# The last norm of a decoder layer: one root for each token tile, or one for each pair

**Trace summary.** How to read it: one execution, slowest core, us unless ns; L and a number is a source line. 1 busy time by engine, 2 the same in 40 slices (tenths; PEclk the granted TensorE clock), 3 DMA queues, 4 the chain that set the end, 5 groups by cost and what they waited for, 6 DMA issues and landing times.

```text
span 496.7 us, 7389 instructions
## 1 busy us (share of the span) xinstructions
PE 469.9 (95%) x2366; PEld 356.5 (72%) x2366; DVE 345.9 (70%) x744; ACT 277.8 (56%) x552; POOL 98.9 (20%) x141
## 2 busy tenths in 40 slices
PE   7798999999999999999999997899999999999990
PEld 7776676767777777777787886677777777777760
DVE  3847484747475754757643678888897798698795
ACT  4524545454536366865820444675976877678432
POOL 3020000000000000010200001416675555554100
PEclk9999999999999999999999999999999999999996
DMA  7159121212111111720000675897999999962534
GB/s 291 29 175 362 64 70 50 69 51 73 52 65 62 56 65 41 285 96 1 2 0 1 253 245 226 296 377 273 422 424 427 418 373 399 371 259 102 233 127 169
DMA packets 18388, 91.34 MB, mean 184 GB/s; under 512 B 6593, under 2 KB 6721, under 8 KB 13568
## 3 DMA queue, kind: packets, MB, share of 16 engines
q1 hardware_dynamic: 13552, 83.47, 44.2%
q0 software_dynamic: 4816, 7.61, 4.2%
HBM read 89.23 MB, written 15.73 MB: 211 GB/s over the span
## 4 chain that ended last, share of the span: by engine, by line
PE 69%; DVE 15%; DMA 5%; issue 5%; ACT 4%; SPq 0%; DVEq 0%; POOL 0%; ACTq 0%
PE bank L561 24%; PE bank L826 3%; PE bank L587 3%; PE bank L685 3%; PE bank L687 3%; PE bank L686 3%; PE bank L598 3%; PE bank L608 3%; PE bank L833 3%; PE bank L831 3%; PE bank L832 3%; PE bank L854 2%; PE bank L858 2%; PE bank L856 2%; DMA set<-w_expert 2%
## 5 line engine op out<-in xcount | busy, mean ns | idle before, releaser
L982 ACT ACTIVATE attn<-attn,neg_max 128x128 f32<-128x128 f32 (+3 forms) x48 | 26.6, 558 | 54.5 <-DVE neg_max L1290 54.5
L561 PE MATMUL bank<-hT_high,w_qv_high 128*128 128x512 f32 x128 | 52.1, 407 | 1.1 <-DVE hT_low L1257 0.7
L561 PE MATMUL bank<-hT_low,w_qv_high 128*128 128x512 f32 x128 | 50.2, 392 | 0.0
L561 PE MATMUL bank<-hT_high,w_qv_low 128*128 128x512 f32 x128 | 50.0, 390 | 0.0
L1580 DVE TENSOR_TENSOR set_low<-set,gu_high 128x1024 fp32r<-128x1024 f32 x36 | 43.0, 1221 | 5.0 <-ACT gu_high L1126 3.3
L478 POOL TENSOR_SCALAR_AFFINE_SELECT wide<-wide 128x128 f32<-128x128 f32 x8 | 4.0, 516 | 184.8 <-ACT wide L1053 184.8
L1126 ACT ACTIVATE gu_high<-set 128x1024 fp32r<-128x1024 f32 x36 | 36.8, 1059 | 6.2 <-DMA set<-w_expert 3.4
L831 PE MATMUL bank<-gu_high,xT_high 128*128 128x512 f32 x96 | 38.8, 404 | 0.0
L832 PE MATMUL bank<-gu_high,xT_low 128*128 128x512 f32 x96 | 37.4, 389 | 0.0
L1290 DVE CUSTOM_DVE_ANT_0 attn<-bank,attn 128x128 f32<-128x128 f32 (+3 forms) x48 | 21.9, 488 | 16.2 <-issue 15.6
L1359 DVE SCALAR_TENSOR_TENSOR x_rows<-bank,mix_root,x_rows 128x512 f32<-128x512 f32 x24 | 17.9, 750 | 18.2 <-PE bank L687 18.0
(11 more groups left out here) (274 smaller groups left out, 1209.4 us busy)
## 6 DMA issues: line engine op xcount, KB each, us to landing
set<-w_expert SPq DMA_DIRECT2D x12, 2048.0 KB, 26.7
w_raw<-w_qkv SPq DMA_DIRECT2D x24, 512.0 KB, 3.5
set<-w_expert SPq DMA_DIRECT2D x12, 1024.0 KB, 27.4
attn<-w_expert SPq DMA_DIRECT2D x4, 2048.0 KB, 26.4
mixer_w<-w_out SPq DMA_DIRECT2D x1, 4096.0 KB, 14.1
attn<-w_expert SPq DMA_DIRECT2D x4, 1024.0 KB, 21.5
set<-y_dram SPq DMA_DIRECT2D x4, 1024.0 KB, 8.5
x_rows<-x SPq DMA_DIRECT2D x4, 512.0 KB, 6.0
```

The lines of the kernel that those rows point to most:

```text
L561: mm = pe.matmul(dst[:, :], w_split[w][of_w][:, c, :], hT[of_h][:, c, :], start=(c + k == 0), stop=(c == KC - 1 and k == 2))
L982: act.activation(prob[:, u % 4, 0:w], prob[:, u % 4, 0:w], ACT.Exp, bias=neg_max[:, u:u + 1], scale=-1.0, accum_out=den[:, u:u + 1]).then_ ...
```

**Old kernel.**

- median of 3 runs: 499.62 us (499.16 to 500.38)
- the profiled execution's own time: 498.41 us
- its span: 496.7 us
- mean granted TensorE clock: 0.992
- busy share of the span: TensorE, VectorE, ScalarE, GpSimd: 95%, 70%, 56%, 20%
- variance of tile 0 starts (VectorE): 482.45 us
- last row of tile 3 ends (VectorE): 492.22 + 1.41 = 493.63 us

**Task.**

```python
def rms_norm(x, g):
    xf = x.astype(jnp.float32)
    y = xf * lax.rsqrt(jnp.mean(xf * xf, axis=-1, keepdims=True) + NORM_EPS)
    return (y * g.astype(jnp.float32)).astype(x.dtype)

def reference(x, ...):
    for l in range(DEPTH):
        x = mixer_sublayer(x, ...)
        x = x + hierarchical_moe(rms_norm(x, ln2_g[l]), ...)
    return rms_norm(x, final_norm_g)          # the last norm
```

**Patch.** ScalarE squares two tiles in a row and then takes one root over both columns of `var`; VectorE makes both variances in one operation and refines both roots in one Newton step, then multiplies the two tiles. This is done twice.

```diff
@@ ScalarE
-            def last_root(t):
-                root(var[:, t:t + 1], rs[:, t:t + 1], lambda: act.wait_ge(root_in, 12 + t), root_ready)
-
-            for t in range(TILES):
-                square_x(t)
-                last_root(t)
+            for n in range(2):
+                square_x(2 * n)
+                square_x(2 * n + 1)
+                root(var[:, 2 * n:2 * n + 2], rs[:, 2 * n:2 * n + 2], lambda: act.wait_ge(root_in, 12 + n), root_ready)
@@ VectorE
+            def last_roots(n):
+
+                tiles = slice(2 * n, 2 * n + 2)
+                dve.wait_ge(sq2_done, 4 * n + 4)
+                for t in range(2 * n, 2 * n + 2):
+                    if t in SUM_TILES:
+                        own.step(dve.tensor_tensor(ss[:, t:t + 1], ss[:, t:t + 1], ss_half[:, t:t + 1], ALU.add))
+                variance(var[:, tiles], ss[:, tiles], D)
+                dve.wait_ge(root_in, 12 + n)
+                refine(var[:, tiles], rs[:, tiles], nt[:, tiles])
+
             def finish(t):
 
-                dve.wait_ge(sq2_done, 2 * t + 2)
-                if t in SUM_TILES:
-                    own.step(dve.tensor_tensor(ss[:, t:t + 1], ss[:, t:t + 1], ss_half[:, t:t + 1], ALU.add))
-                variance(var[:, t:t + 1], ss[:, t:t + 1], D)
-                dve.wait_ge(root_in, 12 + t)
-                refine(var[:, t:t + 1], rs[:, t:t + 1], nt[:, t:t + 1])
                 if t not in SUM_TILES:
                     dve.scalar_tensor_tensor(out=h2_rows[:, t, :], in0=x_rows[:, t, :], scalar=rs[:, t:t + 1], in1=gain_row[:, :],
                                              op0=ALU.mult, op1=ALU.mult).then_inc(out_ready[t], 1)
@@
             dve.wait_ge(gain_in, 48)
-            for t in range(TILES):
-                finish(t)
+            for n in range(2):
+                last_roots(n)
+                finish(2 * n)
+                finish(2 * n + 1)
```

**Forecast.** VectorE's work from about 480 us on was taken to bound the tail. Chains saved -2.8, tile 1's squares +0.1 and store crowding +0.1 make -2.6 us: 499.62 to 497.0 us, 8 times in 10 between 496.2 and 498.1.

**Outcome.** Run time went down by 0.5%.

| | before | after |
|---|---|---|
| median | 499.56 us (20 runs, 496.73 to 502.42) | 496.92 us (20 runs, 495.80 to 500.16) |
| ratio of after to before, 95% interval | | 0.995 (0.9934 to 0.9966) |
| the profiled execution's own time | 498.41 us | 497.55 us |
| its span | 496.7 us | 495.8 us |
| VectorE: the last additions (128x512 x4) end | 482.53 us | 484.33 us |

The change made the kernel faster by 2.64 us in the median. In the two profiled executions the spans differ by only 0.9 us, but the tail, the stretch that the change touches, is shorter by 11.10 - 8.43 = 2.67 us; the work ahead of it, which the change leaves alone, ended 1.80 us later in this execution.

A forecast was written before the change was run, and what follows sets the result against it.

The forecast's parts named there:

- Four short chains become two: -2 x 1.4 = -2.8 us: Last norm, VectorE: variance, root and refinement done twice instead of four times, saving 2.8 us on the chain ending last.
- Two columns should cost what one does: Last norm's short chain: operations on 128x1 values are fixed cost, so a second column was to add nothing.
- Added: the first root now needs tile 1's squares too, +0.1 us: First pair: tile 1's square ends at about 482.5 to 482.6 us, against 482.45 for the variance before; costs 0.1 us.
- The later pair's squares fit under the rows of tiles 0 and 1: ScalarE's squares of tiles 2 and 3 run while VectorE makes two long rows; no cost was put on them.
- A little crowding of the last stores, +0.1 us: Kernel's end: the last two rows and stores come 1.4 us apart, each store needing 2.6 us; costs 0.1 us.
- The untouched 480 us ahead shift: Work before the tail: run-to-run shifts plus full store crowding could give 499.9 us; within 0.3% 0.08, slower 0.02.

**Why the prediction came out as it did.**

The prediction was 497.0 us, between 496.2 and 498.1; the median was 496.92 us, 2.64 us less than before, where -2.6 us had been forecast. The mechanism held: fewer short steps on the chain of work that ends last, less a new wait. Four of its sizes were off (two chains by -0.18 us, a second column by +0.09, the wait by +0.15, the stores by -0.1 us), and that they cancel to -0.04 us is luck. So is the closeness of the median: its interval of 0.9934 to 0.9966 is a gain of 1.7 to 3.3 us, and against the 499.08 us of 35 further runs of the kernel before it would be 2.16 us.

**The main cause.** At the end of the kernel VectorE and ScalarE make, for the last norm, a chain of short steps on one value for each row (variance, two steps of ScalarE for the root, four operations of refinement), and VectorE then a long row of 1024 values. These short steps take nearly as long for two columns as for one: a 128x1 operation of the refinement took 0.15 to 0.16 us, a 128x2 or 128x4 one 0.16 to 0.17 us; the chain took 1.49 us for one column and 1.54 us for two or four. The change makes two such chains instead of four, on the chain of work that ends last, and the tail (from the end of the last additions to the end of the last row on VectorE) fell from 11.10 to 8.43 us, by 2.67 us. With squares, rows and stores still in pairs but a chain for every tile put back, the tail was 11.36 us and the kernel took 499.45 us against 499.08 us for the one before on the same chip (ratio 1.0003, 0.9983 to 1.0024): the whole gain went away with the sharing, so that it is neither the order nor the pairs of rows or stores. In the Trainium skill, "VectorE: DVE Perf Modes", section "Rules for kernel authors", chained operations come with the advice "Minimize op *count*, not sems". The traces agree on the count: ten operations of VectorE fewer (734 against 744), two chains of 1.49 us fewer. No run here varies the semaphores alone.

**"Four short chains become two: -2 x 1.4 = -2.8 us."** The largest term, the variance, root and refinement of two tiles. Right in kind, too small in size: the chain is 1.49 us, and two are 2.98 us. The 1.4 us came from subtracting the printed duration of the row, 1.29 us, from the period of 2.69 us. But the next operation starts before the printed end of the row: the period of two rows together was 488.44 - 486.04 = 2.40 us, 1.20 us for each. Start to start (483.94 - 482.45) gives 1.49 us directly.

**"Two columns should cost what one does."** Nearly: +0.05 us for each chain, +0.09 us in all, which the sum left out.

**"Added: the first root now needs tile 1's squares too, +0.1 us."** The wait is real, but it is 0.25 us. The square and its accumulator read did take 1.15 us (483.24 to 484.39). What the sum left out are the hand-overs: 0.09 us from the end of tile 1's additions (483.15) to the start of the square, and 0.11 us from the end of the accumulator read to the variance; the additions themselves took 1.30 us where 1.24 had been put. With the pairs' order and a chain for each tile the kernel shows the term alone: its tail was 11.36 us, 0.26 us over the 11.10 us of the kernel before.

**"The later pair's squares fit under the rows of tiles 0 and 1."** The squares of tiles 2 and 3 were to cost nothing, since VectorE is busy with two long rows meanwhile. Right: in the kernel after they end at 487.55 us, and VectorE comes for them at 488.44. With only tiles 2 and 3 paired they have one row less to hide under, and VectorE waits 0.15 us; with all four tiles under one root they hide under nothing, the wait is 3.19 us, and of the 4.4 us that three chains fewer would give 1.18 us is left in the tail.

**"A little crowding of the last stores, +0.1 us."** None: from the last row's end to the span's end it is 3.04 us, against 3.07 before, though the last two rows start 1.21 us apart and not 1.4 us, as was forecast. Only with all four rows in a run did it reach 3.19 us, while the stores moved 406 to 408 GB/s. At that rate the 512 KB of a store move in about 1.3 us, half of its 2.6 us from issue to landing. The Trainium skill, "DMA: Bandwidth & Descriptors", section "Anatomy of one DMA — SWDGE (gpsimd) path", states a fixed cost of about 2.0 us and 436 GB/s for a transfer issued by GpSimd. These stores are issued by SyncE; their time beyond the bytes is about 1.3 us by the trace.

**"The untouched 480 us ahead shift."** They do, in single executions: the last additions of the profiled executions end at 482.53 us before, 484.33 after, and between 482.95 and 486.39 in the four experiments. In the pair before and after most of it goes with TensorE's granted clock, which was 1.00 in the profile before and 0.50 in the profile after between 294 and 300 us: there the kernel after went from 0.52 us ahead to 1.52 us behind. Medians of 20 runs each leave 2.64 us, and the tail gives 2.67 us; no lasting shift of the untouched part shows, though the interval would hide one of up to about 1 us. It isn't shown how much of the scatter over all runs the clock makes.

**What to carry to other kernels.**

Where a chain of operations on a value or two for each row lies on the path that ends last, its time goes by the number of operations and hand-overs and hardly by their width (shown here for one, two and four columns): do it once for several tiles. Stop where the wait for the last tile's input eats the next saving: here two tiles to a root shorten the tail by 2.67 us, four tiles by 1.18 us. Price a chain from start to start, and compare a change of half a per cent in the stretch that it touches, since spans of single executions differ by more.

**What was not expected of the hardware.**

The same stretch of TensorE work at the start of the routing ran at a granted clock of 1.00 in one execution and of 0.50 in another: its eight 128x512 matmuls took 3.68 us in the one and 5.98 us in the other, and the ranges of the two kernels' mean clocks are nearly the same (0.984 to 0.992 and 0.983 to 0.993). And four stores, each issued 1.2 us after the last, delayed the last by only about 0.1 to 0.2 us (3.19 against 3.07 us from the last row's end to the span's end, and up to 2.8 against 2.6 us from issue to landing).
